# The recurrent (LRU) stage reordered: recurrent halves first, gate halves last

## What was changed

1. Chunks of input weights now hold two tiles of u or two of y, and come in the order u, then y: the first four u tiles in the stage's first chunks, then `s12`, `g0`, `g1`, `s14` (u), `s0` (y), `g2`, `g3`, `s2`, `s4`, `s6` (y), and the four output chunks.
2. VectorE convolves straight from PSUM, each tap on a shorter slice; the padded copy U, ScalarE's copies to it and GpSimd's memsets are gone. The four copies of RG, IG, VV, QQ no longer share two buffers each; hP has 3.
3. `lru_scan` of ScalarE is cut up into `lru_tanh`, `lru_exp` and `lru_root`, called for two pairs n close together; the gelus come last, from PSUM. One VectorE step (1 - x) goes to GpSimd.
4. Output chunk 0 is multiplied for both halves of the tokens at once; chunks 1, 2 and 3 for t = 0 first, then held, and for t = 1 afterwards inside the next stage's `rest`.
5. VectorE and ScalarE call `split(132)` instead of `split(133)` ahead of the next stage.

```diff
-    a_type("lru_first", 0, 512, 8, 4)
-    for kind, n in (("s", 2), ("s", 3), ("s", 4), ("g", 0), ("s", 5), ("g", 1), ("s", 6), ("s", 7), ("g", 2),
-                    ("d", 0), ("g", 3), ("d", 1), ("d", 2), ("d", 3)):
+    a_type("lru_w_in", 1024, 512, 8, 4)
+    for kind, n in (("s", 12), ("g", 0), ("g", 1), ("s", 14), ("s", 0), ("g", 2), ("g", 3), ("s", 2), ("s", 4),
+                    ("s", 6), ("d", 0), ("d", 1), ("d", 2), ("d", 3)):
...
+        U_BANK, Y_BANK, G_BANK = (4, 5, 0, 1), (2, 3, 0, 6), (6, 4, 6, 4)
...
@@ GpSimd @@
-            for i in range(4):
-                e.memset(U[i][:, :, 0:3], 0.0).then_inc(u_pad, 1)
+            def lru_decay(n):
+                e.wait_ge(fade, n + 1)
+                e.tensor_scalar(RG[n], RG[n], -1.0, 1.0, ALU.mult, ALU.add).then_inc(decay, 1)
...
@@ ScalarE @@
-                e.activation(Y[n], ps[:, b:b + 2, 0:256], ACT.Gelu_apprx_tanh).then_inc(y_gelu, 1)
-                e.activation(U[n][:, :, 3:259], ps[:, b:b + 2, 256:512], ACT.Copy).then_inc(u_in, 1)
+            def lru_gelu(n):
+                e.wait_ge(used, pair_at("lru_w_in", 2 * n, 2 * n + 1) + 1)
+                e.activation(Y[n], halves(Y_BANK[n]), ACT.Gelu_apprx_tanh).then_inc(y_gelu, 1)
...
+            split(119)
+            split(120)
             split(121)
-            lru_conv(0)
             lru_split(0)
             split(122)
-            lru_conv(1)
+            lru_split(1)
+            lru_gate(0)
+            lru_tanh(0)
+            split(123)
+            lru_gate(1)
+            lru_exp(0)
+            lru_tanh(1)
             split(124)
-            lru_gate(0)
-            lru_split(1)
+            lru_exp(1)
+            lru_split(2)
+            lru_root(0)
             split(125)
-            lru_conv(2)
-            lru_scan(0)
-            lru_split(2)
+            lru_root(1)
+            lru_split(3)
             split(126)
-            lru_gate(1)
+            lru_gate(2)
             split(127)
+            lru_gate(3)
+            lru_tanh(2)
+            lru_exp(2)
+            lru_tanh(3)
+            split(128)
+            lru_exp(3)
+            lru_root(2)
+            lru_gelu(0)
+            lru_gelu(1)
+            lru_gelu(2)
+            split(129)
             lru_hidden(0)
-            lru_scan(1)
-            split(128)
-            lru_conv(3)
-            split(129)
-            lru_gate(2)
-            lru_split(3)
+            lru_root(3)
             lru_hidden(1)
+            lru_hidden(2)
+            lru_gelu(3)
             split(130)
-            lru_scan(2)
             split(131)
-            lru_gate(3)
-            lru_hidden(2)
-            lru_scan(3)
             lru_hidden(3)
-            split(133)
+            split(132)
...
@@ VectorE: lru_conv @@
+                u = halves(U_BANK[n])
+                for back in range(4):
...
+                        d, v = UC[n][:, c, back:256], u[:, c, 0:256 - back]
...
@@ TensorE @@
+            turned("mix1", two(4) + two(5))
             e.wait_ge(resid, RESID["mix1", 1])
-            lru_in(2)
-            turned("mix1", pairs(two(4) + two(5)))
-            lru_in(3)
-            e.wait_ge(u_in, 1)
-            lru_in(4)
+            lru_in(12, U_BANK[2])
             lru_gate(0)
-            lru_in(5)
             lru_gate(1)
-            e.wait_ge(u_in, 3)
-            lru_in(6)
-            lru_in(7)
+            lru_in(14, U_BANK[3])
+            lru_in(0, Y_BANK[0])
             lru_gate(2)
-            e.wait_ge(u_in, 2)
-            lru_down(0)
             lru_gate(3)
-            lru_down(1)
-            lru_down(2)
+            lru_in(2, Y_BANK[1])
+            e.wait_ge(conv, 6)
+            lru_in(4, Y_BANK[2])
+            e.wait_ge(gate_sig, 10)
+            lru_in(6, Y_BANK[3])
+            lru_ready(0)
+            e.wait_ge(y_gelu, 3)
+            e.wait_ge(conv, 8)
+            lru_down(0, 0)
+            lru_down(0, 1).then_inc(used, 1)
+            lru_ready(1)
+            lru_down(1, 0)
+            lru_ready(2)
+            lru_down(2, 0)
+            lru_ready(3)
+            lru_down(3, 0).then_inc(half, 1)
 
             def rest(beside):
-                d_part(held(d_at("lru_w_out", 3)), 1, hP[1], 0, False, True).then_inc(used, 1)
+                lru_down(1, 1).then_inc(used, 1)
+                lru_down(2, 1).then_inc(used, 1)
                 beside()
+                lru_down(3, 1).then_inc(used, 1)
```

More of the change, by code:

```diff
@@ L77, in chunk_list @@
     mlp(lambda j: [[("ffn_in0", f), ("ffn_in0", 22 + f)] for f in (2 * j, 2 * j + 1)], "ffn_out0", 11, "ffn_first0", 1)
-    a_type("lru_first", 0, 512, 8, 4)
-    for kind, n in (("s", 2), ("s", 3), ("s", 4), ("g", 0), ("s", 5), ("g", 1), ("s", 6), ("s", 7), ("g", 2),
-                    ("d", 0), ("g", 3), ("d", 1), ("d", 2), ("d", 3)):
+    a_type("lru_w_in", 1024, 512, 8, 4)
+    for kind, n in (("s", 12), ("g", 0), ("g", 1), ("s", 14), ("s", 0), ("g", 2), ("g", 3), ("s", 2), ("s", 4),
+                    ("s", 6), ("d", 0), ("d", 1), ("d", 2), ("d", 3)):
         if kind == "s":
-            s_type([("lru_w_in", n), ("lru_w_in", 8 + n)], 8)
+            s_type([("lru_w_in", n), ("lru_w_in", n + 1)], 8)
         elif kind == "g":
@@ L173, in program @@
         aL = sb("aL", [128, 8, 256], F32R)
-        RR = sb("RR", [128, 4608], F32R)
+        RR = sb("RR", [128, 5120], F32R)
         bc = sb("bc", [128, 1024])
@@ L215, in program @@
                              "head_norm"))
-        u_pad, y_gelu, u_in, conv, u_hi, u_lo, gate_sig, gate_x = (
-            sem(n) for n in ("u_pad", "y_gelu", "u_in", "conv", "u_hi", "u_lo", "gate_sig", "gate_x"))
-        scan_act, scan_out, h_hi, h_lo = (sem(n) for n in ("scan_act", "scan_out", "h_hi", "h_lo"))
+        y_gelu, conv, u_hi, u_lo, gate_sig, gate_x = (
+            sem(n) for n in ("y_gelu", "conv", "u_hi", "u_lo", "gate_sig", "gate_x"))
+        tanh_in, exp_in, root_in, fade, decay, scan_out, h_hi, h_lo = (
+            sem(n) for n in ("tanh_in", "exp_in", "root_in", "fade", "decay", "scan_out", "h_hi", "h_lo"))
         act = (aH, aL)
@@ L290, in buf @@
                     for i in range(count)]
[L291 to L294, removed]
+        Y, UC, RG = buf(0, 256, 4), buf(2048, 256, 4), buf(4096, 256, 4)
+        IG, VV, QQ = buf(6144, 256, 4), buf(8192, 256, 4), buf(10240, 256, 4)
+        WW = UC
+        hP = [tuple(RR[:, (2 * j + i) * 512:(2 * j + i + 1) * 512].rearrange("p (f t) -> p f t", f=2)
+                    for i in range(2)) for j in range(3)]
+        uP = [tuple(RR[:, 3072 + (2 * j + i) * 512:3072 + (2 * j + i + 1) * 512].rearrange("p (f t) -> p f t", f=2)
                     for i in range(2)) for j in range(2)]
-        hP = [tuple(RR[:, 2048 + (2 * j + i) * 512:2048 + (2 * j + i + 1) * 512].rearrange("p (f t) -> p f t", f=2)
-                    for i in range(2)) for j in range(2)]
+        U_BANK, Y_BANK, G_BANK = (4, 5, 0, 1), (2, 3, 0, 6), (6, 4, 6, 4)
         def up_bank(f):
@@ L303, in two, with halves @@
             return [ps[:, b, 0:256], ps[:, b, 256:512]]
-        def l_bank(f):
-            return (0 if f // 2 == 1 else 4) + f % 2
+        def halves(b):
+            return ps[:, b, :].rearrange("p (f t) -> p f t", f=2)
         def pairs(out):
@@ L435, in _, with lru_gated @@
                 row_power(("mix1", t), 1024)
-            e.wait_ge(half, HALF["ffn_out0"])
-            for i in range(4):
-                e.memset(U[i][:, :, 0:3], 0.0).then_inc(u_pad, 1)
-            for n in range(4):
+            def lru_gated(n):
                 e.wait_ge(gate_sig, 4 * n + 4)
-                e.tensor_tensor(IG[n % 2], IG[n % 2], UC[n], ALU.mult).then_inc(gate_x, 1)
+                e.tensor_tensor(IG[n], IG[n], UC[n], ALU.mult).then_inc(gate_x, 1)
+            def lru_decay(n):
+                e.wait_ge(fade, n + 1)
+                e.tensor_scalar(RG[n], RG[n], -1.0, 1.0, ALU.mult, ALU.add).then_inc(decay, 1)
+            for n in (0, 2):
+                lru_gated(n)
+                lru_gated(n + 1)
+                lru_decay(n)
+                lru_decay(n + 1)
             for t in range(2):
@@ L739, in _ @@
             split(115)
-            stage("mix1", None, no_wait, "lru_first", a_at("lru_first", 0, 512, 8)[1], 117, 119,
+            stage("mix1", None, no_wait, "lru_w_in", a_at("lru_w_in", 1024, 512, 8)[1], 117, 119,
                   lambda t: xn[:, t, 0:512])
[L744 to L749, removed]
-                e.activation(Y[n], ps[:, b:b + 2, 0:256], ACT.Gelu_apprx_tanh).then_inc(y_gelu, 1)
-                e.activation(U[n][:, :, 3:259], ps[:, b:b + 2, 256:512], ACT.Copy).then_inc(u_in, 1)
             def lru_split(n):
@@ L757, in lru_split @@
                 e.activation(uP[n % 2][0], UC[n], ACT.Copy).then_inc(u_hi, 1)
+            def lru_gelu(n):
+                e.wait_ge(used, pair_at("lru_w_in", 2 * n, 2 * n + 1) + 1)
+                e.activation(Y[n], halves(Y_BANK[n]), ACT.Gelu_apprx_tanh).then_inc(y_gelu, 1)
```

(164 more changed lines are left out.)

## The program it belongs to

```python
def rglru_mixer(h, w_in, conv_w, conv_b, wa, ba, wx, bx, lam, w_out):
    proj = h @ w_in                       # (256, 1024) @ (1024, 2048)
    y, u = jnp.split(proj, [LRU_WIDTH], axis=-1)
    y = jax.nn.gelu(y.astype(jnp.float32))
    u_pad = jnp.pad(u, ((0, 0), (CONV_WIDTH - 1, 0), (0, 0)))
    uc = conv_b
    for tap in range(CONV_WIDTH):         # 4 taps
        uc = uc + u_pad[:, tap:tap + S, :] * cw[tap]
    ub = uc.reshape(B, S, LRU_BLOCKS, LRU_BW)          # 4 blocks of 256
    r  = jax.nn.sigmoid(einsum('bsnc,ncd->bsnd', ub, wa) + ba)
    ig = jax.nn.sigmoid(einsum('bsnc,ncd->bsnd', ub, wx) + bx)
    log_a = -LRU_C * r * jax.nn.softplus(-lam)
    a = jnp.exp(log_a)
    b_in = jnp.sqrt(-jnp.expm1(2.0 * log_a)) * (ig * uc)
    _, hs = lax.associative_scan(combine, (a, b_in), axis=1)   # h_t = a_t h_(t-1) + b_t
    return (hs * y).astype(h.dtype) @ w_out
```

## The kernel as it stood

| | before |
|---|---|
| median of 3 runs | 1056.14 us |
| profiled execution: its time / its span | 1056.65 us / 1054.9 us |
| TensorE matmul busy | 1004.5 us (95%), 6300 instructions |
| VectorE busy | 639.7 us (61%) |
| ScalarE busy | 499.8 us (47%) |
| GpSimd busy | 70.7 us (7%) |
| the LRU stage with its turn to the next stage | about 764 to 866 us of the span |
| PE / VectorE / ScalarE busy in 758 to 866 us | 94.35 / 81.15 / 76.52 us of 108 |
| mean granted TensorE clock in 758 to 866 us | 0.91 |

### Profiler output for the unedited kernel

The page is one execution under the profiler, slowest core; times in us unless marked ns, Lnnn a source line. Parts: engine busy times, 40 slices in busy tenths (PEclk is TensorE's granted clock), DMA queues, the critical chain, the costliest instruction groups (busy, mean ns, idle before and its releaser), DMA issues.

```text
span 1054.9 us, 14925 instructions
## 1 busy us (share of the span) xinstructions
PE 1004.5 (95%) x6300; PEld 901.0 (85%) x6300; DVE 639.7 (61%) x663; ACT 499.8 (47%) x560; POOL 70.7 (7%) x87
## 2 busy tenths in 40 slices
PE   5999999989999999999889999999999689999997
PEld 5887787879999987998878999999799569999995
DVE  5565776566655547668756654545578856555553
ACT  4565545355534435642125443434469845344341
POOL 0100000000000001007610000000001200000000
PEclk9999999999999999999999999999999889999999
DMA  8554332447555533753212745454354426554531
GB/s 310 192 202 189 120 121 100 160 161 278 181 181 198 191 129 142 275 181 120 81 40 95 284 163 202 176 211 168 120 194 146 160 80 250 209 200 160 200 121 40
DMA packets 27138, 177.51 MB, mean 168 GB/s; under 512 B 3392, under 2 KB 3648, under 8 KB 7360
## 3 DMA queue, kind: packets, MB, share of 16 engines
q1 hardware_dynamic: 27072, 176.55, 45.6%
HBM read 175.49 MB, written 1.05 MB: 167 GB/s over the span
## 4 chain that ended last, share of the span: by engine, by line
PE 82%; ACT 7%; DVE 6%; issue 2%; DMA 1%; POOL 1%; DVEq 0%; POOLq 0%; ACTq 0%; SPq 0%
PE ps L1342 25%; PE ps L1343 25%; PE ps L1344 25%; PE ps L1671 3%; DVE wL L838 2%; ACT wH L457 2%; PE ps L1374 2%; DMA raw<-w_stream 1%; ACT xn L461 1%; ACT L779 0%; POOL st L392 0%; DVE xr L1038 0%; DVE xn L864 0%; ACT L781 0%; PE ps L1473 0%
## 5 line engine op out<-in xcount | busy, mean ns | idle before, releaser
L838 DVE TENSOR_TENSOR wL<-raw,wH 128x2048 fp32r<-128x2048 f32 (+3 forms) x164 | 367.9, 2253 | 225.0 <-ACT wH L457 225.0
L457 ACT ACTIVATE wH<-raw 128x2048 fp32r<-128x2048 f32 (+3 forms) x164 | 303.8, 1861 | 177.6 <-PE ps L1344 161.4
L1342 PE MATMUL ps<-aL,wH 128*128 128x256 f32 x1088 | 308.0, 283 | 0.0
L1344 PE MATMUL ps<-aH,wH 128*128 128x256 f32 x1088 | 307.9, 283 | 0.0
L1343 PE MATMUL ps<-aH,wL 128*128 128x256 f32 x1088 | 307.9, 283 | 0.0
L1343 PEld LDWEIGHTS ps<-aH,wL 128*128 128x128 f32 x1088 | 208.7, 192 | 1.2
L1342 PEld LDWEIGHTS ps<-aL,wH 128*128 128x128 f32 x1088 | 208.7, 192 | 1.2
L1344 PEld LDWEIGHTS ps<-aH,wH 128*128 128x128 f32 x1088 | 208.7, 192 | 0.0
L1342 PE MATMUL ps<-wL,RR 128*128 128x512 f32 (+1 forms) x384 | 150.6, 392 | 2.2 <-DVE RR L850 2.2
L1342 PE MATMUL ps<-wL,aH 128*128 128x512 f32 (+2 forms) x336 | 137.1, 408 | 13.6 <-issue 4.3
L1343 PE MATMUL ps<-wH,RR 128*128 128x512 f32 (+1 forms) x384 | 149.8, 390 | 0.0
(11 more groups left out here) (185 smaller groups left out, 838.2 us busy)
## 6 DMA issues: line engine op xcount, KB each, us to landing
raw<-w_stream SPq DMA_DIRECT2D x153, 1024.0 KB, 4.8
bc<-rows_in SPq DMA_DIRECT2D x5, 512.0 KB, 7.3
raw<-w_stream SPq DMA_DIRECT2D x5, 512.0 KB, 4.2
FF<-rows_in SPq DMA_DIRECT2D x5, 512.0 KB, 6.4
raw<-w_stream SPq DMA_DIRECT2D x4, 576.0 KB, 4.5
raw<-w_stream SPq DMA_DIRECT2D x2, 768.0 KB, 7.6
xr<-x_in SPq DMA_DIRECT2D x2, 512.0 KB, 5.5
xn<-rows_in SPq DMA_DIRECT2D x1, 1024.0 KB, 4.2
```

The lines of the kernel that those rows point to most:

```text
L457: e.activation(wH[:, i % NHL, 0:wd], raw[:, i % NRAW, 0:wd], ACT.Copy).then_inc(hi, 1)
L838: e.tensor_tensor(wL[:, i % NHL, 0:wd], raw[:, i % NRAW, 0:wd], h.bitcast(F32), ALU.subtract).then_inc(lo, 1)
L1342: e.matmul(out, lhs[0], rhs[1], start=start, stop=False)
L1344: return e.matmul(out, lhs[0], rhs[0], start=False, stop=stop)
```

## On the chip

Faster: a run takes 1.3% less time than it did.

The changed kernel takes 1042.72 us (median of 4 runs, 1042.53 to 1042.97) against 1056.03 us for the kernel before in the same comparison: a ratio of 0.9873, with a 95% interval of 0.9856 to 0.9890. That is 13.3 us less.

The account below looks back on a forecast made before the run. TensorE sets the pace except at the LRU stage's end, where it waits for VectorE's split halves, behind them ScalarE (99% busy). Of 22 us to be won, about 8 were kept for costs: gain 14 us, 1042 us, range 1037 to 1049.

Parts of the forecast that it names:

- What was there to be won: 22 us: End of the LRU stage, where TensorE does not set the pace: some 22 us are there to be won.
- ScalarE's relief: six loads and four copies, 9.7 us: LRU stage: about six function-table loads (7.7 us) and the four copies of u (about 2 us) leave ScalarE.
- The convolution about 5 us earlier: LRU stage: the convolution starts some 5 us earlier, since the turn now precedes the first input product.
- The last hidden half, whose ScalarE step started at 842.54 us before, near 832 us: End of the LRU stage: the last hidden half, its ScalarE step at 842.54 us before, should come near 832.
- The held products fill the row norm: Two held second-row products (about 5.5 us) run during VectorE's residual and first-row norm, where TensorE idled (844 to 857 us).
- One weight split fewer ahead of the residual: Ahead of the residual: VectorE no longer splits the next stage's second chunk first; no size of its own given.
- The costs: about 8 us for new waits and a stretch at the low clock: LRU stage: about 8 of the 22 us kept for short waits (turn, gates 1 and 3, output chunks) and possible low clock.
- The slower way, 1062 us: Output product 0: grouping holds ScalarE up, TensorE stands some 15 us, low clock follows, about 1062 us; chance of slower 0.03.

## Review

### Why the prediction came out right, and which terms did not

The forecast was 1042 us, a gain of 14 us; measured were 1042.72 us, 13.3 us less than before. The main cause of the 13.3 us is that ScalarE and VectorE finish the LRU stage's split halves earlier, so that most of TensorE's wait for them is gone, and so are the stretches at a granted clock of 0.50, 20.49 us of the stage before. Before, TensorE was busy for only 3.79 of 10 us from 814 to 824 us; ScalarE (9.87 us) and VectorE (9.76 us) were both full, and the chain of work that ended last ran through ScalarE from 821 to 839 us. TensorE's wait for split halves fell from 9.4 to 3.7 us, and its clock in the stage rose from 0.91 to 1.00. With six ScalarE table loads (7.7 us) put back into the changed kernel it took 1050.00 us, 6.5 us more; with the first convolution started one input product later it took 1049.03 us, 6.0 us more.

Point by point:

- **What was there to be won: 22 us.** No run shows this sum. TensorE was idle for 13.1 us from 814 to 864 us, 13.65 us over the whole stage, which leaves some 9 us of the 22 for the low clock. In place of those 9 the runs showed 6.05 us: by so much TensorE's busy time for the same work fell, with the granted clock at 1.00 all through the stage. The clock had stood at 0.50 for 20.49 us in three stretches, but in part over time in which TensorE was idle anyway: in the longest, from 820.50 to 830.74 us, TensorE was busy for 5.76 us, and in all of them for 14.55 us. In them started 24 matmuls of 128x256 and 22 of 128x512; at 0.09 and 0.20 us more for each, an estimate from the two rates of starts above, they took some 6.6 us longer. The half microsecond between that and 6.05 is not explained.
- **ScalarE's relief: six loads and four copies, 9.7 us.** It was seven loads, 15 before and 8 after, because the stage's first activation is now a sigmoid, the function that the MLP ahead of it uses too, and no load stands before it (779.22 us); before, one stood ahead of the first gelu (771.67 us). ScalarE's busy time in the stage fell from 76.52 to 65.48 us, by 11.0 us. It was on the path, as the changed kernel with six loads put back shows (1050.00 us).
- **The convolution about 5 us earlier.** It starts at 769.34 us and not at 776.06, 6.7 us earlier. With the turn of the first four u tiles alone put back behind the first input product the time is 1049.03 us.
- **The last hidden half, whose ScalarE step started at 842.54 us before, near 832 us.** That step starts at 829.68 us, 2.3 us earlier than forecast; VectorE's half follows it and is complete at 832.45 us.
- **The held products fill the row norm.** TensorE is busy for 10.00 of 10 us from 834 to 844 us. With only these products put back to their old place the kernel took 1049.15 us, with a 4.3 us wait in the norm and a lower clock behind it, a loss of 5.8 us.
- **One weight split fewer ahead of the residual.** Before, VectorE split two weight chunks (4.50 us) right ahead of the residual; after, the residual waits 0.98 us for TensorE and no longer for a split. What this is worth was not measured by itself.
- **The costs: about 8 us for new waits and a stretch at the low clock.** 1 us ahead of the turn was 0.25 us in the trace; the waits ahead of gates 1 and 3, forecast at 1 to 2 us each, were 1.88 and 1.25 us; the 3 us among the output chunks were 0.31 us of idle time from 824 to 834 us. Waits that the forecast did not name stood ahead of gates 0 and 2 (0.26 and 0.43 us) and of an input product (0.77 us), and no stretch at the low clock came. In all 5.70 us of idle time remained where 8 us had been set aside. That made up for the oversized sum, 19.7 us (13.65 + 6.05) and not 22. So the path was right, but that 1042 us came out so near was luck: two errors of 2.3 us with opposite signs.
- **The slower way, 1062 us**, asked for ScalarE to be held up by the grouping. It was not: the first hidden half started at 818.98 us, and TensorE's longest wait for any split half in the stage was 1.9 us.

The parts do not add. The old kernel with the held products alone took 1055.65 us (ratio 0.9992, 0.9982 to 1.0001), about nothing, yet on top of the reordering it is worth 5.8 us. In the old kernel those products already ran in a hole, the wait for the last halves; moving them to the norm opened that hole by as much (waits for halves from 9.4 to 13.4 us). Only with the halves early is the norm the hole that is left. Likewise the losses of the three runs that undid one part each (5.8 us for the held products, 6.5 us for six loads, 6.0 us for the early turn) sum to 18.3 us, more than the whole gain of 13.3 us, though with some 2 us of uncertainty on each that excess is not beyond doubt. Each is the value of a part with the others in place, and not a share.

What stays open: the weights in the order u, then y with the gelus last, VectorE's reading of PSUM instead of a padded copy, the step given to GpSimd and the weight split moved behind the residual were not tried by themselves, and the grouping of ScalarE's functions was not tried on the old kernel.

### What to carry to other kernels

Where one engine stands at the end of a stage, find out which engine wrote the operand it waits for, and follow the chain back from there: here the wait named VectorE, both VectorE (98%) and ScalarE (99%) were full in the 10 us from 814 us, and only the chain showed ScalarE to be the limit. An order of activations that needs fewer function loads paid there (six loads of 1.28 us cost 6.5 us here), even though ScalarE's average over the kernel is only 47%. Work that can be held for a later hole is worth something only if it doesn't fill a hole now; test it on both versions before crediting it.

### What the runs showed of the hardware

**VectorE's scans took longer beside a GpSimd multiplication.** The timeline after shows a scan pair (two instructions) of 2.39 us where the same pair takes 1.27 us elsewhere, and a GpSimd multiplication that begins inside it:

```profile
800.88 2.39 DVE L1303 TENSOR_TENSOR_SCAN FF<-FF 128x256 f32<-128x256 f32 x2
801.42 1.29 POOL L441 TENSOR_TENSOR FF<-FF 128x512 f32<-128x512 f32 x1 [5.85 <-ACT FF L769]
```

The two views of the scan's line, after and before (duration min/median/max in ns), show that single scans differ:

```profile
L1303 DVE TENSOR_TENSOR_SCAN FF<-FF x8: 666/692/1778, 800.9 to 826.2; 128x256 f32<-128x256 f32 x8
```

```profile
L1286 DVE TENSOR_TENSOR_SCAN FF<-FF x8: 664/680/692, 802.6 to 841.0; 128x256 f32<-128x256 f32 x8
```

One scan that takes 0.68 us elsewhere took up to 1.78, about 1.1 us more, and GpSimd's instruction lasted 1.29 us. In the kernel with six ScalarE loads put back the GpSimd multiplications fell elsewhere, and all four pairs took 1.27 us. Not every overlap cost VectorE time: in the kernel with the late turn the pair at 810.31 us took 2.33 us, with a multiplication that began at 810.72 us, 0.41 us into it, and the pair at 806.56 us took 1.27 us, with one that began at 807.47 us, 0.91 us into it. In the changed kernel's first pair GpSimd's instruction ends at 802.71 us and the second scan at 803.27 us, 0.56 us later. So the changed kernel lost some 2.2 us of VectorE in its first two scan pairs (2.39 and 2.33 us), and both lie on the chain of work that ended last; what they cost the end was not measured. It is no loss against the kernel before, which lost about as much beside GpSimd's multiplications in its split halves. One of them takes 0.69 us elsewhere and took 1.78 us while GpSimd multiplied from 833.55 to 835.70 us:

```profile
834.47 1.78 DVE L850 TENSOR_TENSOR RR<-FF,RR 128x512 fp32r<-128x512 f32 x1
```

Two others took 2.36 us together, from 822.96 us, beside a multiplication that ended at 824.17 us.

**The same idle time did not always bring the low clock.** From 774 to 784 us the changed kernel had TensorE busy for 7.86 us at a granted clock of 1.00; the kernel with the two held products put back to their old place, whose TensorE list differs only in later work, had 7.76 us busy there and 0.86. The longest wait of TensorE in the stage was each time overlapped or followed by a clock of 0.50: in the kernel before the wait of 7.2 us that ended at 824.98 us (0.50 from 820.50 to 830.74 us), with six loads put back that of 6.0 us to 827.12 us (0.50 from 824.36 to 831.19 us), with the late turn that of 5.7 us to 780.42 us (0.50 from 779.28 to 786.11 us), and with the held products put back that of 4.3 us to 845.20 us (0.50 from 846.04 to 849.45 us).
